# A recurrence kernel whose block inverses are re-laid through a compact scratch image and spread on chip

**Profiler page.** The page is one execution under the profiler, slowest core; times in us unless marked ns, Lnnn a source line. Parts: engine busy times, 40 slices in busy tenths (PEclk is TensorE's granted clock), DMA queues, the critical chain, the costliest instruction groups (busy, mean ns, idle before and its releaser), DMA issues.

```text
span 420.7 us, 9912 instructions; the slowest of 8 cores (407.7 to 420.7 us)
## 1 busy us (share of the span) xinstructions
PE 368.9 (88%) x4250; PEld 293.5 (70%) x4250; DVE 271.8 (65%) x411; ACT 211.0 (50%) x310; POOL 102.4 (24%) x36
## 2 busy tenths in 40 slices
PE   2799999999989979979798967679898999999994
PEld 1588866888758868868697756656356787777773
DVE  3594786998859597855666556530545667756673
ACT  3692597976423323224213215441764776776642
POOL 2000000000002030000000000000097689889890
PEclk9999999999999989989989999999899999999999
DMA  7993001011151667756933774634609999999901
GB/s 171 299 343 119 1 2 50 2 50 50 26 115 26 76 160 144 205 126 89 205 95 49 185 180 163 215 111 182 250 17 312 319 338 343 338 328 337 365 2 51
DMA packets 63371, 67.67 MB, mean 161 GB/s; under 512 B 52320, under 2 KB 52960, under 8 KB 61920
## 3 DMA queue, kind: packets, MB, share of 16 engines
q1 hardware_dynamic: 63328, 67.04, 54.7%
HBM read 61.15 MB, written 5.78 MB: 159 GB/s over the span
## 4 chain that ended last, share of the span: by engine, by line
PE 53%; DVE 15%; DMA 13%; issue 7%; ACT 5%; POOL 5%; SPq 2%; DVEq 0%; ACTq 0%
PE banks L341 13%; PE banks L1140 5%; PE bank L1117 5%; PE bank L341 5%; DMA f_raw<-in_w_down 4%; PE banks L2028 4%; DMA f_raw<-in_w_gu 4%; POOL f_lo L943 3%; ACT f_hi L932 3%; PE bank L2028 3%; PE banks L1156 3%; DMA xin<-in_x_t 2%; DVE f_lo L943 2%; DMA inv_scratch<-LM 2%; PE bank L1248 2%
## 5 line engine op out<-in xcount | busy, mean ns | idle before, releaser
L943 POOL TENSOR_TENSOR f_lo<-f_raw,f_hi 128x1024 fp32r<-128x1024 f32 (+2 forms) x17 | 88.6, 5212 | 164.3 <-ACT f_hi L932 163.6
L943 DVE TENSOR_TENSOR f_lo<-f_raw,f_hi 128x3072 fp32r<-128x3072 f32 (+2 forms) x17 | 56.0, 3306 | 23.9 <-ACT f_hi L932 23.7
L932 ACT ACTIVATE f_hi<-f_raw 128x4096 fp32r<-128x4096 f32 (+1 forms) x17 | 59.6, 3525 | 21.6 <-DMA f_raw<-in_w_gu 11.7
L341 PE MATMUL banks<-hhi,w_hi 128*128 128x512 f32 x104 | 44.8, 431 | 10.7 <-DVE hlo L716 10.7
L341 PE MATMUL banks<-hhi,w_lo 128*128 128x512 f32 x104 | 41.7, 401 | 0.0
L341 PE MATMUL banks<-hlo,w_hi 128*128 128x512 f32 x104 | 41.4, 398 | 0.0
L322 POOL TENSOR_TENSOR w_lo<-w_raw,w_hi 128x1024 fp32r<-128x1024 f32 x1 | 2.4, 2396 | 126.4 <-ACT w_hi L315 126.4
L341 PEld LDWEIGHTS banks<-hhi,w_hi 128*128 128x128 f32 x104 | 20.2, 195 | 17.6 <-DVE hlo L716 11.6
L1688 ACT ACTIVATE R<-bank 64x256 f32<-64x256 f32 x30 | 11.3, 377 | 36.3 <-PE bank L1248 35.5
L1117 PE MATMUL bank<-x_last,w_own 128*128 128x129 f32 (+2 forms) x176 | 28.3, 308 | 0.0
L2028 PE MATMUL banks<-f_hi,h2hi 128*128 128x512 f32 x64 | 25.7, 402 | 1.7 <-DVE h2lo L2158 1.7
(11 more groups left out here) (269 smaller groups left out, 850.6 us busy)
## 6 DMA issues: line engine op xcount, KB each, us to landing
f_raw<-in_w_gu SPq DMA_DIRECT2D x11, 2048.0 KB, 16.0
f_raw<-in_w_down SPq DMA_DIRECT2D x5, 2048.0 KB, 16.9
w_own<-in_w_in SPq DMA_DIRECT2D x11, 512.0 KB, 7.2
xin<-in_x_t SPq DMA_DIRECT2D x8, 512.0 KB, 11.8
wo<-in_w_out SPq DMA_DIRECT2D x8, 512.0 KB, 6.9
w_raw<-in_w_in SPq DMA_DIRECT2D x7, 512.0 KB, 4.5
inv_scratch<-zeros SPq DMA_DIRECT2D x4, 512.0 KB, 13.3
n_scratch<-N SPq DMA_DIRECT2D x16, 128.0 KB, 2.9
```

The lines of the kernel that those rows point to most:

```text
L341: mm = pe.matmul(o, w[s][:, k, :], x[:, q, k, :], start=k == 0 and n == 0, stop=k == KD - 1 and n == 2)
L932: act.activation(fhi[f % len(fhi)][:, 0:n], fraw[i][:, 0:n], ACT.Copy).then_inc(s_fhi, 1)
L943: eng.tensor_tensor(flo[i][:, c], fraw[i][:, c], fhi[f % len(fhi)][:, c].bitcast(F32), ALU.subtract).then_inc(signal, 1)
```

**Old kernel.**

| | us |
|---|---|
| median of 3 runs | 419.85 (417.61 to 420.4) |
| the profiled execution's own time | 422.87 |
| its span, slowest core (core 3) | 420.7 |
| spans of the 8 cores | 407.7 to 420.7 |
| TensorE busy in the span | 368.9 (88%) |
| VectorE | 271.8 (65%) |
| ScalarE | 211.0 (50%) |
| GpSimd | 102.4 (24%) |

**Reference program.**

```python
def step(S, inp):
    r_t, w_t, k_t, v_t, kk_t, a_t = inp
    sa = jnp.einsum('bhvk,bhk->bhv', S, -kk_t)
    S = (S * w_t[:, :, None, :]
         + sa[..., None] * (kk_t * a_t)[:, :, None, :]
         + v_t[..., None] * k_t[:, :, None, :])
    return S, jnp.einsum('bhvk,bhk->bhv', S, r_t)
```

**Modification.**

- The second scratch tensor holds only the 16 columns of each row's own block: 256 values to each of 2 x 128 token rows (8 heads x 16 transposed, 8 heads x 16 straight). Nothing in it has to be zero, so the zero buffer, its memset and the 8 zero stores of stage 1 go.
- XT of a tile is read with one DMA (128 rows of 512 bytes) into a compact buffer in place of two with pieces of 256 bytes; X with four DMAs of 64 rows of 256 bytes, in place of four of 256 pieces of 256 bytes.
- GpSimd spreads each compact buffer to 64 columns by a product with a block mask, two operations of 128x256 to each of XT and X, 32 in all. TensorE waits for GpSimd in place of the DMA, and GpSimd, in place of SyncE, waits for the matmuls that still read the old X or XT.
- So that heads lie in the order that the compact rows need, `picture` stores N in four DMAs to a tile in place of two, of half the size.
- The store of the inverses writes the same 64-byte pieces, now next to each other. `mixb` moves to the place of LM.

```diff
-    d_i = nc.dram_tensor("inv_scratch", (4 * ZERO,), F32, kind="Internal").ap()
+    d_i = nc.dram_tensor("inv_scratch", (2 * P * INV,), F32, kind="Internal").ap()
...
-            sp.wait_ge(s_set, 2)
-            for o in range(0, 4 * ZERO, ZERO):
-                sp.dma_start(bass.AP(d_i.tensor, o, [[T, P], [1, T]]), zeros[:, :]).then_inc(s_zero, 16)
-                sp.dma_start(bass.AP(d_i.tensor, o + T * P, [[8, P], [1, 8]]), zeros[:, 0:8]).then_inc(s_zero, 16)
...
             def coupling(u):
-                pe.wait_ge(s_xt[u % 2], 32 * (u // 2) + 32)
+                pe.wait_ge(s_xts, 2 * u + 2)
...
             def solved(u):
-                pe.wait_ge(s_xl[u % 2], 64 * (u // 2) + 64)
+                pe.wait_ge(s_xs, 2 * u + 2)
...
                 for q in range(2):
-                    sp.dma_start(bass.AP(d_n.tensor, (t % 2) * 64 * IMG + q * 4 * IMG, [[SUB, SUB], [8 * IMG, H], [1, SUB]]),
-                                 N[t][rows(q), :, :]).then_inc(s_img, 16)
+                    for e in range(2):
+                        sp.dma_start(bass.AP(d_n.tensor, (64 * e + 8 * (t % 2) + 4 * q) * IMG, [[SUB, SUB], [16 * IMG, NP], [1, SUB]]),
+                                     N[t][rows(q), e::2, :]).then_inc(s_img, 16)
...
-                sp.dma_start(bass.AP(d_i.tensor, 0, [[IMG2, P], [P, 2 * BLK], [1, BLK]]),
+                sp.dma_start(bass.AP(d_i.tensor, 0, [[BLK, H], [BLK * INV, 2 * P // BLK], [H * BLK, 2 * BLK], [1, BLK]]),
                              LM.rearrange("p (r j) -> p r j", j=BLK)).then_inc(s_img2, 16)
...
+            def transposed_in(t):
                 sp.wait_ge(s_img2, 16 * (t // 2) + 16)
+                if t >= 2:
+                    sp.wait_ge(s_xts, 2 * t - 2)
+                sp.dma_start(XT_in[t % 2].rearrange("p e a n -> p (e a n)"), stored(t, 0, 0, H * BLK)).then_inc(s_xt[t % 2], 16)
...
+            def spread(dst, src, signal):
+                for e in range(2):
+                    pool.tensor_tensor(dst[:, e::2, :].rearrange("p a (b n) -> p a b n", n=BLK),
+                                       src[:, e, :, :].unsqueeze(2).to_broadcast([P, NP, SUB // BLK, BLK]), part, ALU.mult).then_inc(signal, 1)
+            def transposed(t):
+                pool.wait_ge(s_xt[t % 2], 16 * (t // 2) + 16)
+                if t >= 2:
+                    B.result(pool, ("Q", t - 2))
+                spread(XT[t % 2], XT_in[t % 2], s_xts)
+            def straight(t):
+                pool.wait_ge(s_xl[t % 2], 64 * (t // 2) + 64)
+                if t >= 2:
+                    B.result(pool, ("G", t - 2))
+                spread(X[t % 2], X_in[t % 2], s_xs)
```

More of the change, by code:

```diff
@@ L46 @@
 DNK = 4
-C_ID, C_STR, C_INC, C_OFF, C_LID, C_LUP, C_BLK, C_ONE, C_PAIR, C_END = np.cumsum(
-    [0, P, SUB, SUB, SUB, BLK * BLK, BLK * BLK, P, P, 4]).tolist()
+C_ID, C_STR, C_INC, C_OFF, C_LID, C_LUP, C_BLK, C_ONE, C_PAIR, C_PART, C_END = np.cumsum(
+    [0, P, SUB, SUB, SUB, BLK * BLK, BLK * BLK, P, P, 4, SUB // BLK]).tolist()
 R_MU, R_W0, R_A0, R_KK, R_KA, R_RK, R_GG, R_GB, R_N1, R_N2, R_END = np.cumsum(
@@ L77, in constants @@
     c[:, C_PAIR:C_PAIR + 2] = s // HD == np.arange(2)[None, :]
+    c[:, C_PART:C_END] = u // BLK == np.arange(SUB // BLK)[None, :]
     return c
@@ L104, in hybrid_block @@
     IMG = BLK * SUB + BLK
-    IMG2 = 2 * BLK * P + BLK
-    ZERO = (T + 8) * P
+    INV = 2 * H * BLK
     d_n = nc.dram_tensor("n_scratch", (2 * 64 * IMG,), F32, kind="Internal").ap()
-    d_i = nc.dram_tensor("inv_scratch", (4 * ZERO,), F32, kind="Internal").ap()
+    d_i = nc.dram_tensor("inv_scratch", (2 * P * INV,), F32, kind="Internal").ap()
     with root:
@@ L202, in hybrid_block @@
         K = [at(f"K{i}", kb, [P, H, SUB]) for i, kb in enumerate((160, 162, 168.125, 170.125, 48, 50, 52, 70))]
-        zeros = at("zeros", 196.4375, [P, T])
         LA, LV, LM, LY = (at(n, kb, [P, w]) for n, kb, w in (("LA", 200.5, 320), ("LV", 201.75, 320),
@@ L212, in hybrid_block @@
         XT = [at(f"XT{i}", 136 + 2 * i, [P, H, SUB]) for i in range(2)]
+        X_in, XT_in = ([at(f"{n}_in{i}", kb + i / 2, [P, 2, NP, BLK]) for i in range(2)] for n, kb in (("X", 134), ("XT", 135)))
         Q = [at(f"Q{i}", 192.3125 + 2 * i, [P, 2, NP, SUB]) for i in range(2)]
@@ L233, in hybrid_block @@
         gT = at("gT", 132, [P, NP, P])
-        mixb = at("mixb", 134, [P, NP, P])
+        mixb = at("mixb", 203, [P, NP, P])
         prod = at("prod", 56, [P, NP, P])
@@ L266, in hybrid_block @@
         s_x = [sem(f"x{k}_landed") for k in range(KD)]
-        s_par, s_cst, s_up, s_zero = sem("par_landed"), sem("cst_landed"), sem("lora_landed"), sem("scratch_zeroed")
+        s_par, s_cst, s_up = sem("par_landed"), sem("cst_landed"), sem("lora_landed")
         s_set, s_xhi, s_xlo, s_xsq, s_acc = sem("set"), sem("x_hi"), sem("x_lo"), sem("x_squared"), sem("x_summed")
@@ L493, in stage1_gpsimd @@
             marks = cum[:, :, :, :].rearrange("p h a (s n) -> p (h a s) n", n=SUB + 1)[:, :, 0]
-            for n, (m, v) in enumerate(((praw[:, 0:4], 0.0), (zeros[:, :], 0.0), (marks, 0.0), (resets[:, :, :], 1.0),
+            for n, (m, v) in enumerate(((praw[:, 0:4], 0.0), (marks, 0.0), (resets[:, :, :], 1.0),
                                         (resets[:, :, 0], 0.0), (expo, -0.5), (gn_eps, GN_EPS))):
@@ L498, in stage1_gpsimd @@
                 pool.memset(m, v).then_inc(s_set, 1)
-            pool.wait_ge(s_set, 7)
+            pool.wait_ge(s_set, 6)
             tile_low(pool, NPRE - 1)
@@ L564, in decay @@
                 if place_of[n] == 0:
-                    act.wait_ge(s_set, 3)
+                    act.wait_ge(s_set, 2)
                 ins = act.activation(v, b[:, :].rearrange("p (s n) -> p s n", n=SUB), ACT.Sigmoid, bias=par[:, R_W0 + p:R_W0 + p + 1])
@@ L580, in exponentials @@
                     act.wait_ge(s_kt, i - 1)
-                elif i == 1:
-                    act.wait_ge(s_zero, 128)
                 for m, scale in ((ein, -DECAY), (einv, DECAY)):
@@ L756, in summed @@
                 if place_of[n] == 0:
-                    dve.wait_ge(s_set, 5)
+                    dve.wait_ge(s_set, 4)
                 v = cum[:, n // NP, n % NP, :]
@@ L954, in hybrid_block @@
         s_xl, s_xt = ([sem(f"rec_{n}{i}_landed") for i in range(2)] for n in ("x", "xt"))
+        s_xs, s_xts = sem("rec_x_spread"), sem("rec_xt_spread")
         s_part, s_ktq, s_nrq = sem("own_out_part"), sem("key_tokens_kept"), sem("own_products_kept")
@@ L1513, in picture @@
                 for q in range(2):
-                    sp.dma_start(bass.AP(d_n.tensor, (t % 2) * 64 * IMG + q * 4 * IMG, [[SUB, SUB], [8 * IMG, H], [1, SUB]]),
-                                 N[t][rows(q), :, :]).then_inc(s_img, 16)
+                    for e in range(2):
+                        sp.dma_start(bass.AP(d_n.tensor, (64 * e + 8 * (t % 2) + 4 * q) * IMG, [[SUB, SUB], [16 * IMG, NP], [1, SUB]]),
+                                     N[t][rows(q), e::2, :]).then_inc(s_img, 16)
             def blocks_in(i):
-                sp.wait_ge(s_img, 64 * i + 64)
+                sp.wait_ge(s_img, 128 * i + 128)
                 if i:
@@ L1530, in inverses_out, with stored @@
                         sp.wait_ge(s_xl[n], 64 * i)
-                        sp.wait_ge(s_xt[n], 32 * i)
-                else:
-                    sp.wait_ge(s_zero, 128)
-                sp.dma_start(bass.AP(d_i.tensor, 0, [[IMG2, P], [P, 2 * BLK], [1, BLK]]),
+                        sp.wait_ge(s_xt[n], 16 * i)
+                sp.dma_start(bass.AP(d_i.tensor, 0, [[BLK, H], [BLK * INV, 2 * P // BLK], [H * BLK, 2 * BLK], [1, BLK]]),
                              LM.rearrange("p (r j) -> p r j", j=BLK)).then_inc(s_img2, 16)
-            def diagonals(t, start, crossing):
+            def stored(t, j, start, width):
+                return bass.AP(d_i.tensor, ((t % 2) * P + j * SUB) * INV + start, [[INV, P if width > NP * BLK else SUB], [1, width]])
@@ L1539, in diagonals @@
+            def transposed_in(t):
                 sp.wait_ge(s_img2, 16 * (t // 2) + 16)
-                step = SUB * 2 * P + SUB
-                for j in range(2):
[L1542 to L1564, removed]
+                if t >= 2:
+                    sp.wait_ge(s_xts, 2 * t - 2)
+                sp.dma_start(XT_in[t % 2].rearrange("p e a n -> p (e a n)"), stored(t, 0, 0, H * BLK)).then_inc(s_xt[t % 2], 16)
@@ new lines, in straight_in @@
+            def straight_in(t):
+                sp.wait_ge(s_img2, 16 * (t // 2) + 16)
+                if t >= 2:
+                    sp.wait_ge(s_xs, 2 * t - 2)
+                half = NP * BLK
+                for j in range(2):
+                    sp.dma_start(X_in[t % 2][rows(j), 0, :, :].rearrange("p a n -> p (a n)"), stored(t, j, H * BLK, half)
+                                 ).then_inc(s_xl[t % 2], 16)
+                    sp.dma_start(X_in[t % 2][rows(j), 1, :, :].rearrange("p a n -> p (a n)"), stored(t, 1 - j, H * BLK + half, half)
```

(26 more changed lines are left out.)

**Forecast.** It took TensorE to bound the kernel; 0 to 1.1 us gained ahead of the first coupling and perhaps 1 to 3 us elsewhere were summed to 2.8 us off 419.85, giving 417.0 us, range 412 to 421.

**Effect.** Run time went up by 1.0%.

The kernel became slower: 424.01 us (median of 8 runs, lowest 421.72) against 420.12 us (median of 8, lowest 417.61) on the same chips. The ratio is 1.010, with a 95% interval of 1.0062 to 1.0138.

The account below looks back on a forecast made before the run.

Parts of the forecast that it names:

- strongest way to the other side: Store of the inverses over fewer DMA engines lands 5 us later, first inversion 1 us late: 425 us; slower by over 1% 0.10.
- The store keeps its 4096 pieces of 64 bytes; I leave its 7.31 us.: Ahead of the first coupling, the store of the inverses was to take an unchanged 7.31 us.
- The read of the first XT: Ahead of the first coupling: one issue of 0.6 us and a landing of 2.4 us, estimated from 3.68.
- The spreading of one matrix: GpSimd's two operations of 256 elements to a partition on the first XT: 1.4 to 2.7 us.
- The sum made of them: Ahead of the first coupling: store, issue, landing and spreading in place of 12.8 us, 0 to 1.1 us gained.
- GpSimd is idle there: While the first XT is read, GpSimd was to have no other work; no extra time was counted.
- Later spreads have a tile's time each, so they should hide: GpSimd's spreads for tiles after the first were to cost nothing, with a tile's time for each.
- The doubled stores of the triangular matrices: Ahead of the first inversion, up to 1 us of extra issues, probably covered by VectorE's other work.
- The zero stores of stage 1: Removing 2 MB of zeros was to gain nothing, as TensorE runs almost without a gap there.
- Less traffic, fewer waits of SyncE and a better clock: Other loads, the head of SyncE's queue and a shorter idle stretch before clock 0.92 might give 1 to 3 us more.

Follow-up runs that it names:

- the fast-store kernel: Changed kernel with inverses stored lane by lane (16x16 block with its transpose) as one evenly spaced run, read in 64-byte pieces: 420.95 and 423.16 us.
- the pair with and without the gap: Changed kernel, inverses lane by lane, read in 64-byte pieces, with then without 256 bytes left after every 16 lanes: 420.72 to 422.29, then 420.95 and 423.16 us.

**Why the prediction was wrong.**

The prediction was 417.0 us (412 to 421), 2.8 us faster than before; measured was 424.01 us against 420.12, a ratio of 1.010. It gave "slower by over 1%" a chance of 0.10. Its strongest way to the other side came to 425 us, near the measured time, but by luck: it had the store land 5 us later and the first inversion start 1 us late, where the first two stores took 1.9 and 3.3 us longer (medians over the cores) and the first one started on time, 27.5 us after the first K in both kernels.

There are two causes, and the larger is GpSimd. Both act before the third coupling: its result Q comes 69.6 us after VectorE's first operation of the recurrence (the first K) in place of 63.8, and nothing more is lost behind it.

The first cause is the on-chip spreading. It adds some 21 us of GpSimd work to the stage; TensorE's first coupling waits for it, it stands behind GpSimd's four sums x_last, and VectorE's operations with two inputs in on-chip memory take longer beside it. With the store made as fast as before (6.5 and 5.7 us; this kernel also reads the compact image in 64-byte pieces), the third Q still came 67.1 us after the first K, which leaves 3.3 of the 5.8 us. GpSimd's 32 products alone, added to the kernel before with nothing waiting for them in the recurrence, brought that Q 1.8 us later and gave a ratio of 1.0062 (1.0006 to 1.0119) on the whole time.

The second cause is the store of the inverses. The compact image gives it a target with only 8 outer steps, and its semaphore shows 8 landings at the end in place of 16. Making it fast took 2.5 us off the third Q; of these, 1.8 us are shown by two kernels that differ only in whether the target has 8 outer steps or 4096 (store 9.1 and 6.2 us on core 3, the second one 8.3 and 6.1).

What stays open: how the 3.9 us of the whole time divide, as the times of that pair did not separate them; and 1.5 us at the third Q, which fit the wait for GpSimd in the chain but may hold some of the lower clock (0.93 in place of 0.97 from 120 to 180 us, and 0.94 with the fast store).

Step by step:

- "The store keeps its 4096 pieces of 64 bytes; I leave its 7.31 us." This term of the sum failed: on the slowest core the first store took 9.4 us in place of 7.3, the second 8.9 in place of 5.5. The count of pieces is right; that the same pieces take the same time is not. The trace shows one landing signal 1.6 us after the issue and 8 at the end. The Trainium skill, in "DMA: Bandwidth & Descriptors" under "Why a DMA increments its semaphore by 16 and not by 1", says that the copy is split over the largest number up to 16 that divides the slowest dimensions of both sides, and that the sequencer posts the signals of the unused engines at once; by that rule this store goes over 8, and the trace agrees in both. The prediction had this as its strongest rival, and gave all ways to "slower by over 1%" a tenth.
- What a slow store does to the queue was not in the sum. SyncE's next issue took 5.7 and 5.2 us (2.2 and 1.9 before) on core 3; the second of them is the read of the next diagonal blocks, which landed 8.0 us after its start in place of 5.0 and put 1.9 us of idling in front of VectorE's third inversion, where there was none before.
- The read of the first XT: estimated 2.4 us, measured 1.8. The spreading of one matrix: estimated 1.4 to 2.7 us, measured 1.15. Both terms were priced too high, not too low. The sum made of them, 11.7 to 13.0 us against 12.8, is a gain of -0.2 to 1.1 us and not of 0 to 1.1; and with 1 to 3 us more the middle comes to about 2.5 us, so the 2.8 us of the forecast is not quite what its terms add up to.
- "GpSimd is idle there" (while the first XT is read): false, and this step carried the forecast past the larger cause. The row used to price the spreading was that of x_last, which runs just there, 4.4 us long; the first XT had landed at 148.8 us and was touched at 150.1. With the store made fast the same sums held the first coupling, so that its Q came 41.8 us after the first K in place of 39.5. With the store fast and x_last put behind both first XT, it came at 38.9 us, but the third at 68.3 in place of 67.1: the same GpSimd work then stood beside VectorE's second inversion.
- "Later spreads have a tile's time each, so they should hide": GpSimd's own time does hide, its effect on VectorE doesn't. What VectorE's operations that overlap one of GpSimd take over the shortest of their line and shape went from 2.6 to 7.1 us. The Trainium skill, in "SBUF — State Buffer" under "Who interferes with whom", says that a VectorE instruction with two SBUF inputs contends with a GpSimd instruction that reads SBUF, and that one with at most one, outside the modes that use two ports, does not. The trace agrees: with x_last put behind the first spreading, a product of 8 elements to a partition took 0.96 us beside it in place of 0.16, and a reduction beside GpSimd's next products kept its 0.29.
- The doubled stores of the triangular matrices (`picture`), which VectorE's other work was to cover: right. The first store of the inverses started 27.5 us after the first K both before and after the change, and with the stores of the fast-store kernel put back to two a tile the third Q came no earlier (67.9 us after the first K, in place of 67.1).
- The zero stores of stage 1 counted as nothing: right as far as shown. With them put back the first K came at 110.0 us, without them at 110.2.
- Less traffic, fewer waits of SyncE and a better clock were to give 1 to 3 us more, "which no row shows as a wait". The traffic fell by 5.3 MB and no gain is seen; this was most of the 2.8 us of the forecast, and it had no row behind it. The clock went the other way: from 120 to 180 us, where TensorE's waits around the first coupling lie, the granted clock was 0.93 in place of 0.97.

**What to carry to other kernels.**

When a transfer's layout is compacted, look at the outermost dimension of both sides once evenly spaced steps are taken as one, not only at bytes and pieces: with 8 there, this store took 2 to 3 us longer, and the next issue of that queue was held up too. Count the landings of the semaphore in the trace: 9 in place of 16 gave it away. An idle GpSimd is not free beside a VectorE that bounds a chain of small two-input operations; look for where its work would fall, and compare VectorE's mean length by shape before and after. And a gain that no wait in the profile shows ought not to carry a forecast.

**What the runs showed of the hardware.**

- GpSimd's elementwise products hold up VectorE's two-input operations in on-chip memory for about their own length: an operation of 8 elements to a partition took 0.16 us alone, 0.58 beside a product that takes 0.57 to 0.61, and 0.96 beside one of the x_last sums, 1.0 to 1.2 each. GpSimd is held up too: its four x_last sums took 3.86 us on core 2 of the kernel before and 4.83 where they stood beside the inversion's small operations.
- A store of 4096 pieces of 64 bytes took 7.8 to 9.6 us with 8 landings at the end and 4.7 to 7.3 with 16 (all cores of the two kernels compared and of the pair with and without the gap): not double. The issue behind the first two was held up 4.9 to 5.3 us in place of 2.0 to 2.4 (medians over the cores).
- On core 3 the read of the first XT, 64 KB, landed in 1.8 us as 128 rows of 512 bytes and in 2.4 to 3.0 us as 1024 pieces of 64 bytes.
